# New keys and values of the dilated samples as three more cached rows, by way of DRAM, with one transpose per group

**Profile.** How to read it: one execution, slowest core, us unless ns; L and a number is a source line. 1 busy time by engine, 2 the same in 40 slices (tenths; PEclk the granted TensorE clock), 3 DMA queues, 4 the chain that set the end, 5 groups by cost and what they waited for, 6 DMA issues and landing times. The chain is left out here.

```text
span 2631.0 us, 53824 instructions
## 1 busy us (share of the span) xinstructions
PE 2567.6 (98%) x20841; PEld 2479.6 (94%) x20841; DVE 1601.4 (61%) x2439; ACT 1254.7 (48%) x1948; POOL 195.7 (7%) x307
## 2 busy tenths in 40 slices
PE   7999999999999999999999999998999999999997
PEld 5988988999999999999999998987999999999997
DVE  4556565544565556555654656546777765777766
ACT  5455555433444444443444644435554554554553
POOL 1112111000111111100000001500000000000000
PEclk9999999999999999999999999999999999999999
DMA  6688789667888888866666747954566567666563
GB/s 202 207 266 272 240 254 297 176 180 209 238 233 232 233 232 230 222 193 192 168 178 207 207 131 208 310 172 129 160 176 182 156 187 194 184 184 175 162 186 107
DMA packets 855053, 530.96 MB, mean 202 GB/s; under 512 B 13961, under 2 KB 832065, under 8 KB 854135
## 3 DMA queue, kind: packets, MB, share of 16 engines
q1 hardware_dynamic: 822583, 440.07, 60.8%
q0 software_dynamic: 27312, 86.50, 9.5%
q10 hardware_dynamic: 5032, 2.62, 0.4%
HBM read 499.79 MB, written 33.29 MB: 203 GB/s over the span
## 5 line engine op out<-in xcount | busy, mean ns | idle before, releaser
L572 PE MATMUL bank<-h_hi,weights_hi 128*128 128x264 f32 x4624 | 1338.7, 290 | 16.2 <-DVE h_lo L2767 7.0
L545 DVE TENSOR_TENSOR weights_lo<-weights_raw,weights_hi 128x1024 fp32r<-128x1024 f32 x814 | 959.5, 1221 | 611.3 <-ACT weights_hi L537 611.1
L573 PE MATMUL bank<-h_lo,weights_hi 128*128 128x264 f32 x4624 | 1317.9, 285 | 0.0
L574 PE MATMUL bank<-h_hi,weights_lo 128*128 128x264 f32 x4624 | 1316.8, 285 | 0.0
L572 PEld LDWEIGHTS bank<-h_hi,weights_hi 128*128 128x128 f32 x4624 | 877.3, 190 | 41.9 <-issue 24.4
L537 ACT ACTIVATE weights_hi<-weights_raw 128x1024 fp32r<-128x1024 f32 x814 | 813.7, 1050 | 204.3 <-PE bank L574 196.5
L573 PEld LDWEIGHTS bank<-h_lo,weights_hi 128*128 128x128 f32 x4624 | 878.4, 190 | 2.1 <-issue 1.9
L574 PEld LDWEIGHTS bank<-h_hi,weights_lo 128*128 128x128 f32 x4624 | 873.9, 189 | 0.0
L572 PE MATMUL bank<-y_hi,weights_hi 128*128 128x264 f32 x1232 | 351.7, 285 | 5.0 <-DVE weights_lo L545 2.6
L574 PE MATMUL bank<-y_hi,weights_lo 128*128 128x264 f32 x1232 | 350.3, 284 | 0.0
L573 PE MATMUL bank<-y_lo,weights_hi 128*128 128x264 f32 x1232 | 348.8, 283 | 0.0
(11 more groups left out here) (406 smaller groups left out, 2193.9 us busy)
## 6 DMA issues: line engine op xcount, KB each, us to landing
weights_raw<-in_w_in SPq DMA_DIRECT2D x177, 1024.0 KB, 7.0
weights_raw<-in_w_up SPq DMA_DIRECT2D x88, 1024.0 KB, 5.6
weights_raw<-in_w_down SPq DMA_DIRECT2D x64, 704.0 KB, 4.9
gla_state_sample<-in_state_gla POOLq DMA_DIRECT2D x32, 512.0 KB, 8.5
out_gla_s<-gla_state_sample POOLq DMA_DIRECT2D x32, 512.0 KB, 6.2
weights_raw<-in_w_br_gla SPq DMA_DIRECT2D x16, 1024.0 KB, 6.1
weights_raw<-in_w_mix_out SPq DMA_DIRECT2D x16, 1024.0 KB, 6.2
weights_raw<-in_w_xkv SPq DMA_DIRECT2D x16, 1024.0 KB, 6.7
```

The costliest lines, as they stand in the source:

```text
L545: nc.vector.tensor_tensor(w_lo[:, r, half], raw[:, r, half], w_hi[:, r, half].bitcast(F32), ALU.subtract).then_inc(lo_ready, 1)
L572: nc.tensor.matmul(out, wh, xh, start=first and n == 0, stop=False)
L573: nc.tensor.matmul(out, wh, xl, start=False, stop=False)
L574: mm = nc.tensor.matmul(out, wl, xh, start=False, stop=last and n == len(blocks) - 1)
```

**Old kernel.**

| what | value |
|---|---|
| time, median of 3 runs | 2632.35 us (2630.19 to 2633.02) |
| the profiled execution, span | 2631.0 us |
| granted TensorE clock, mean | 0.993 |
| TensorE busy | 2567.6 us (98%) |
| VectorE busy | 1601.4 us (61%) |
| ScalarE busy | 1254.7 us (48%) |
| GpSimd busy | 195.7 us (7%) |
| moved by DMA | 530.96 MB, mean 202 GB/s |

**Computes.**

```python
def dilated_attn_step(q, kc, vc, dil, n_slots, bias_hj, n_past):   # kc, vc: cache, then the new row
    idx = n_past + jnp.arange(T)[:, None] - jnp.arange(n_slots + 1)[None, :] * dil
    ok = idx >= 0
    kg, vg = kc[:, jnp.maximum(idx, 0)], vc[:, jnp.maximum(idx, 0)]
    s = jnp.einsum('bthe,btjhe->bthj', q, kg) * DIL_HEAD_DIM ** -0.5 + bias_hj[None, None]
    s = jnp.where(ok[None, :, None, :], s, NEG_INF)
    lse = jax.nn.logsumexp(s, axis=-1)
    return jnp.einsum('bthj,btjhe->bthe', jnp.exp(s - lse[..., None]), vg), lse

wts = jax.nn.softmax(jnp.stack(lses, axis=0), axis=0)
y_dil = jnp.sum(wts[..., None] * jnp.stack(outs, axis=0), axis=0)
new_dil.append(jnp.stack([k, v], axis=2))      # the new rows are also outputs
```

**Patch.** Query, key and value of the samples are kept apart from those of the prompt by a second copy, so that one transpose turns the 24 columns of a group. All three are stored to DRAM. The new keys, values and queries of the three groups are then loaded from there as rows 64 to 66 of the third group's key cache, value cache and spread query. VectorE's products with the new keys, the copy of the new values and the diagonals go, and so do TensorE's products with the diagonals.

```diff
-        qkvT = at("qkv", [P, 9, T], R_Z)
+        qkvT = at("qkv", [P, 9, NP], R_Z)
+        qkvsT = at("qkv_of_samples", [P, 9, NS], R_Z + 9216)
+        ROWS = (DSLOTS[0], DSLOTS[1], DSLOTS[2] + 3)
+        NEW = slice(DSLOTS[2], DSLOTS[2] + 3)
+        def new_row(kind, h):
+            return d_qkv[ds(h, 1), kind].rearrange("a g b e -> (a g) b e")
...
+            def v_new_load(h):
+                wait_here(sp, (dq_st, h * 48 + 48))
+                sp.dma_start(vcache[NEW, 2, :, :], new_row(2, h)).then_inc(v_in, 16)
...
                         if j == 3:
                             v_load(h - 1)
+                        if j == 5:
+                            v_new_load(h - 1)
                     if j == 5:
...
                         bias_load(h)
...
```

The first part above is the layout and SyncE's queue; the second, below, is GpSimd, ScalarE, TensorE and VectorE:

```diff
+                pool.dma_start(d_qkv[ds(h, 1), :, g].rearrange("a v b e -> (a v) b e"), qkvs[:, g, :]).then_inc(dq_st, 16)
...
+                pool.dma_start(qspread[0:n, :, :].rearrange("p b e -> p (b e)"), row.to_broadcast([n, NS * E]))\
                     .then_inc(qb_in, 16)
+                if g == 2:
+                    pool.dma_start(qspread[NEW, :, :], new_row(0, h)).then_inc(qb_in, 16)
...
-                    copy(qkvT[:, j, :], bank[p.outs[j]][:, 0:T]).then_inc(evac[p.outs[j]], 1)
+                    copy(qkvsT[:, j, :], bank[p.outs[j]][:, NP:T])
+                    copy(qkvT[:, j, :], bank[p.outs[j]][:, 0:NP]).then_inc(evac[p.outs[j]], 1)
...
                     act.dma_start(kcache[0:n, :, :], src).then_inc(k2_in, 16)
+                    act.wait_ge(dq_st, h * 48 + 48)
+                    act.dma_start(kcache[NEW, :, :], new_row(1, h)).then_inc(k2_in, 16)
...
-                for v in range(3):
-                    mm = turn(bank[7][0:NS, v * P:v * P + P], qkvT[:, 3 * g + v, NP:T], P)
-                mm.then_inc(st(f"qs{g}"), 1)
+                turn(bank[7][0:3 * NS, 0:E], qkvsT[:, 3 * g:3 * g + 3, :].rearrange("p v b -> p (v b)"), P).then_inc(st(f"qs{g}"), 1)
...
-                    for g in range(3):
-                        n = DSLOTS[g]
-                        mm = nc.tensor.matmul(bank[7][0:n, NS * g:NS * g + NS], ssamp[:, g * P:g * P + n],
-                                              ident[0:NS, 0:NS], start=True, stop=True)
+                    nc.tensor.matmul(bank[7][:, 0:NS], ssamp[:, 0:P], ident[0:NS, 0:NS], start=True, stop=True)
+                    for g in (1, 2):
+                        n = ROWS[g]
+                        mm = turn(bank[7][0:n, NS * g:NS * g + NS], ssamp[:, g * P:g * P + n], NS)
...
-                    for g in range(3):
-                        nc.tensor.matmul(bank[3][:, E:E + NS], vnew[:, g, :], pdiag[:, g, :], start=g == 0, stop=False,
-                                         skip_group_check=True)
-                    nc.tensor.matmul(bank[3][:, E:E + NS], dom[:, :], dsel[:, :], start=False, stop=True,
-                                     skip_group_check=True).then_inc(P_DT("pvs"), 1)
+                    nc.tensor.matmul(bank[3][:, E:E + NS], dom[:, :], dsel[:, :], start=True, stop=True)\
+                        .then_inc(P_DT("pvs"), 1)
...
-                n = DSLOTS[g]
-                dve.wait_ge(qb_in, h * 48 + (16 * g + 16))
-                dve.wait_ge(*((k2_in, h * 16 + 16) if g == 2 else (k_in, h * 32 + (16 * g + 16))))
+                n = ROWS[g]
+                dve.wait_ge(qb_in, h * 64 + (16, 32, 64)[g])
+                dve.wait_ge(*((k2_in, h * 32 + 32) if g == 2 else (k_in, h * 32 + (16 * g + 16))))
                 nc.vector.tensor_tensor(kcache[0:n, :, :], kcache[0:n, :, :], qspread[0:n, :, :], ALU.mult)\
...
-                    for g in range(3):
-                        if g:
-                            dve.wait_ge(*V_DT.at(f"nw{g - 1}", h))
-                        nc.vector.tensor_tensor_reduce(out=qk_junk[:, :], in0=qkvs[:, g, 0:E], in1=qkvs[:, g, E:2 * E],
-                                                       scale=1.0, scalar=0.0, op0=ALU.mult, op1=ALU.add,
-                                                       accum_out=snew[:, g:g + 1]).then_inc(V_DT(f"nw{g}"), 1)
-                    dve.wait_ge(*P_DT.at("pvs", h - 1))
-                    nc.vector.tensor_copy(vnew[:, :, :], qkvs[:, :, 2 * E:3 * E]).then_inc(V_DT("vn"), 1)
...
-                    for g in range(3):
-                        nc.vector.tensor_scalar(pdiag[:, g, :], ident[0:NS, 0:NS], ssamp[:, SSEEN + g:SSEEN + g + 1],
-                                                None, ALU.mult).then_inc(V_DT(f"dg{g}"), 1)
```

More of the change, by code:

```diff
@@ L222, in build @@
         pT = at("probs_turned", [P, 3, 384], yt4)
-        qkvs = at("qkv_sample", [NS, 3, 384], yt4 + 4608)
+        qkvs = at("qkv_sample", [3 * NS, 3, E], yt4 + 4608)
         btab = at("bias_table", [P, 3, NP], yt4 + 9216)
         bsamp = at("bias_sample", [NS, 324], yt4 + 12288)
-        qkvT = at("qkv", [P, 9, T], R_Z)
+        qkvT = at("qkv", [P, 9, NP], R_Z)
+        qkvsT = at("qkv_of_samples", [P, 9, NS], R_Z + 9216)
         gates2 = at("gates_pool", [P, 4, T], R_Z + 9504)
@@ L230, in build @@
         ssamp = at("scores_sample", [NS, 324], R_Z + 13728)
-        vnew = at("v_new", [NS, 3, E], R_Z + 15040)
-        qk_junk = at("qk_product", [NS, E], R_Z + 16576)
         sct = at("scores_sample_slots", [P, 3, NS], R_Z + 17088)
@@ L236, in build @@
         dsel = at("sum_of_column_tiles", [P, NS], R_Z + 20832)
-        pdiag = at("new_key_probs", [NS, 3, NS], R_Z + 17280)
-        snew = at("new_key_scores", [NS, 4], R_Z + 17376)
         dst = at("softmax_stats", [P, 8], R_Z + 17392)
@@ L308, in build @@
         d_btab = nc.dram_tensor("scratch_bias_table", [3, 8, P, NP], F32, kind="Internal").ap()
-        d_q = nc.dram_tensor("scratch_dil_q", [8, 3, NS, E], F32, kind="Internal").ap()
+        d_qkv = nc.dram_tensor("scratch_dil_qkv", [8, 3, 3, NS, E], F32, kind="Internal").ap()
         THREE = [0, 1, 2]
@@ L398, in build @@
         A_DT = steps("scalar_dil_tail", "kv2 pt0 pt2 yh se ps0 ps1 om0 om1 om2 om3 yhs")
-        V_DT = steps("vector_dil_tail", "qk2 pt1 m1 sc1 yl nw0 nw1 nw2 vn m2 sc2 sb sbn smx src sn dg0 dg1 dg2 yls")
+        V_DT = steps("vector_dil_tail", "qk2 pt1 m1 sc1 yl m2 sc2 sb smx src sn yls")
         P_DT = steps("tensor_dil_tail", "kv2 qs2 pt0 pt1 pt2 pv sct pst po pvs")
@@ L703, in dil_last @@
                     v_load(7)
+                if j == 4:
+                    v_new_load(7)
             for j in range(DR):
@@ L876, in dil_group @@
                 wait_loop(pool, (V_DT if g == 2 else V_DIL).at(f"qk{g}", h))
-                pool.dma_start(d_q[ds(h, 1), g].rearrange("a b e -> (a b) e"), qkvs[:, g, 0:E]).then_inc(dq_st, 16)
+                pool.dma_start(d_qkv[ds(h, 1), :, g].rearrange("a v b e -> (a v) b e"), qkvs[:, g, :]).then_inc(dq_st, 16)
                 wait_loop(pool, (dq_st, h * 48 + (16 * g + 16)), V_DT.at("m2", h - 1) if g == 0
                           else V_DIL.at("m0", h) if g == 1 else V_DT.at("m1", h))
-                row = d_q[ds(h, 1), g].rearrange("a b e -> a (b e)")
-                pool.dma_start(qspread[:, :, :].rearrange("p b e -> p (b e)"), row.to_broadcast([P, NS * E]))\
+                row, n = d_qkv[ds(h, 1), 0, g].rearrange("a b e -> a (b e)"), DSLOTS[g]
+                pool.dma_start(qspread[0:n, :, :].rearrange("p b e -> p (b e)"), row.to_broadcast([n, NS * E]))\
                     .then_inc(qb_in, 16)
+                if g == 2:
+                    pool.dma_start(qspread[NEW, :, :], new_row(0, h)).then_inc(qb_in, 16)
                 wait_loop(pool, (A_DT if g == 2 else A_DIL).at(f"kv{g}", h))
@@ L889, in dil_group @@
                                        kvtok[:, g, :, m, :]).then_inc(kv_st[g], 16)
-                pool.dma_start(new[:, 0, :, ds(h, 1), :].rearrange("b v a e -> b v (a e)"),
-                               qkvs[:, g, E:3 * E].rearrange("b (v e) -> b v e", e=E)).then_inc(qs_st[g], 16)
+                pool.dma_start(new[:, 0, :, ds(h, 1), :].rearrange("b v a e -> v b (a e)"),
+                               qkvs[NS:3 * NS, g, :]).then_inc(qs_st[g], 16)
                 for s, v in ((kv_st[g], h * (32 if g else 16) + (32 if g else 16)), (qs_st[g], h * 16 + 16)):
@@ L901, in dil_tail @@
                 dil_group(h, 2, G_DT("st2"))
-                wait_loop(pool, V_DT.at("sbn", h - 1))
+                wait_loop(pool, V_DT.at("sb", h - 1))
                 pool.dma_start(bsamp[:, 0:SSEEN + 3], d_sbias[ds(h, 1), 0:SSEEN + 3].to_broadcast([NS, SSEEN + 3]))\
@@ L1200, in dil_tail @@
                     copy(apart[:, 0:2, :], bank[7][:, 0:16].rearrange("p (g b) -> p g b", b=NS)).then_inc(A_DT("ps0"), 1)
-                    copy(apart[0:64, 2, :], bank[7][0:64, 16:24]).then_inc(A_DT("ps1"), 1)
+                    copy(apart[0:ROWS[2], 2, :], bank[7][0:ROWS[2], 16:24]).then_inc(A_DT("ps1"), 1)
                 if k == 7:
@@ L1788, in dil_tail @@
                     pe.wait_ge(*A_DT.at("ps1", h))
-                    pe.wait_ge(*V_DT.at("dg2", h))
```

(30 more changed lines are left out.)

**Predicted.** TensorE was taken to bound the kernel: 0.66, 0.76 and 0.22 us saved make 1.64 per head, 13.1 over eight heads, with no stall expected, giving 2619.5 us, range 2614 to 2632.

**Effect.** The edit cost 0.79% of the run time.

The changed kernel takes 2656.45 us (median of four runs, 2648.40 to 2657.96) against 2632.26 us before (four runs): the ratio is 1.0079, 95% interval 1.0067 to 1.0091. It is slower by about 0.8%, where 0.5% faster was forecast.

The account below looks back on a forecast made before the run.

Parts of the forecast that it names:

- TensorE's saving: Samples' part of each head: fewer transposes (0.66 us), value products (0.76) and probability turns (0.22) save 1.64 us, 13.1 over eight heads.
- The nine more copies per head on ScalarE: ScalarE, each head: nine added copies cost nothing directly, since TensorE bounds the kernel there.
- The length of the hold: SyncE's queue before the sixth weight slot: the new values' load waits for the third group's store, up to 20 us per head.
- the hope that the stores land sooner: Third group's store to DRAM: with the queue empty, stores should land sooner than before; no size given.
- "No stall": Sixth weight slot: weights ready at about 947.6 us, its product starting at 948.5, so no stall expected.
- The rival named in the prediction: Sixth slot 3 us late in seven heads: 21 us lost against 13 gained, 2640 us; slower by over 0.2% given 0.08.

**Why the prediction was wrong.**

**The main cause.** The new load of the values stands in SyncE's queue ahead of a head's sixth weight load and waits for a store that is made late in the head before. The sixth load so leaves about 14 us late (19.6 us after ScalarE's copy of the ninth slot, 5.3 with the new load moved), ScalarE stands still at the split of the sixth slot, the prompt's attention output waits behind that split, and TensorE waits for the output: 17.7 us in seven heads, and the granted clock fell to half in five of them, which cost about 10 us more. With nothing but the load moved three slots later in the queue the kernel took 2619.45 us, 0.59% less than before (interval 0.40% to 0.77%), where the change as made took 2656.45, 0.79% more. So the loss hangs on that place in the queue. Of the 37 us between these two medians the traces show 28 in the seven heads; where the rest lies is in no trace.

**TensorE's saving: right in kind, too small per head.** The prediction said that dropping six of nine small transposes and eight other passes per head saves 1.64 us of TensorE, 13.1 us in all, since TensorE never waits there. With the load moved, a head took 61.61 us against 63.84, so the saving is 2.23 us; 1.36 of it lies between the ninth slot and the next head's third, where 1.20 were reckoned (the three products and two groups' transposes). The starts of one head's small passes in the two traces take the rest apart. The products with the new values and the sum behind them took 0.86 us less (0.76 reckoned), the turn of the probabilities 0.30 (0.22), the three groups' transposes 0.62 (0.66). The last 0.4 us lies in passes whose number did not change, with the passes right behind them: the turns of the scores (0.23) and the products with the cached values (0.20). The nine more copies per head on ScalarE cost nothing, as the prediction said: they are still there in the kernel of 2619.45 us. The stage ended 17.9 us earlier in that kernel's profiled execution. The median gained 13.75, near to the forecast 13.1 partly by luck: the unchanged code behind the stage took 1416.2 us in that execution and 1407.3 in that of the kernel before, and between 1407.3 and 1416.2 in all eight kernels that were profiled, with granted clocks that differ in the same lines of code.

**The length of the hold: right as a bound.** Up to 20 us of hold were read off the trace of before, with the hope that the stores land sooner while the weight loads are held. They did: the third group's store landed within 2.05 us, where the spread that waits for it had followed 4.6 us after it, and the sixth load left about 14 us late. It did not help enough.

**"No stall": the step that failed.** The prediction asked only whether the sixth slot's weights are ready when TensorE multiplies with them, found them ready 0.9 us ahead, and stopped. That answer was even right: with the prompt's output put ahead of the weight split on ScalarE and VectorE, and the loads as late as ever (ScalarE still stood 5.7 to 7.9 us), the kernel took 2622.51 us and TensorE's waits for the output were gone. What was not asked is what else stands behind the split in ScalarE's program. ScalarE takes its instructions in order: the copy of the prompt's output started at 887.15 us, directly behind a split that had waited 7.84 us for its load. The Trainium skill, "TensorE: Matmul & The Clock Gate", section "Architectural detail: the array is 16× 32×32, not 1× 128×128", says that the queues of ScalarE and VectorE are strictly first in, first out; this trace agrees. With the new load moved, the output's low part is ready 4.53 us before TensorE needs it. In all seven heads of the kernel as changed TensorE's wait is what ScalarE stood less these 4.53 us, to 0.01 us: 3.31 us for 7.84 in one head, 1.59 for 6.12 in the next.

**The rival named in the prediction** (the sixth slot late for TensorE in each of seven heads, 2640 us) had the right stretch, the right count of heads and about the right wait per head (2.5 us measured, 3 said), by another way, and left out the clock. The seven heads took 28.2 us more in the changed kernel than with the load moved (459.5 against 7 x 61.61 us): 17.7 are the waits, and the granted clock stood at half for 20.5 us in all, which makes about 10.

**Why the hold was dear in this kernel and cheap in the other.** That the wait alone is the cost was a first explanation, and it fell: the same wait put into the kernel before was to cost 25 to 40 us, and cost 4 (2637.45 us); with a load of the same shape behind it, 6 (2638.93 us). It needs the shorter TensorE work as well. The store chain starts behind the ninth slot at VectorE's pace, while the third slot of the next head now comes sooner: ScalarE copied their products 20.41 us apart in the changed kernel and 21.77 us apart with the wait alone. With TensorE's removed passes put back into the changed kernel, the copies were 21.75 us apart in six of the seven heads, ScalarE stood 3.0 to 8.0 us (6.1 to 7.8 in the change), TensorE's waits fell from 17.7 to 6.3 us, and the kernel took 2638.18 us, 18 us less than the change although TensorE did more. And with the shorter TensorE work and the wait, but without the load behind it, 2643.47 us, against 2619.45 without the wait. The first of the seven heads shows the same within one kernel: its copies are only 20.60 us apart in the three kernels with the long distance, and there TensorE waited longest in each of them (1.63 us with the wait alone, 2.94 with the load behind it, 3.51 with the passes put back). So the saving on TensorE spent the slack that the hold had left; how much of the difference it makes, beside slower loads, was not taken apart.

**What stays open.** In one head of the changed kernel ScalarE stood 5.4 us longer than in a head of the kernel before with the wait alone (7.84 against 2.44): 1.36 by the nearer third slot, 1.5 by a later issue (0.6 of it the new load's), and 2.6 because the sixth load itself took 9.1 us from issue to the split and not 6.5. From issue to split that load took 8.0 to 9.5 us in the seven heads of the changed kernel and of that with the wait alone in it (medians 8.4 and 8.3), and 6.4 to 9.5 us in the three kernels with the long distance (medians 6.6, 6.9 and 7.8). What makes it slower was not tried. The traces of the changed kernel and of that with the wait alone in it are of their shortest executions; the others were 8 to 10 and 4 to 16 us longer and have no trace, so what they add is not shown.

**What to carry to other kernels.**

A wait put into a queue that also feeds weights is to be followed through every engine that takes its work in order: ask not only whether the late data are in time for their reader, but what stands behind the instruction that meets them. Put a load that depends on a late store where the queue passes after that store has landed (three slots later made 2656 into 2619 us). And a saving on the engine that sets the pace uses up the slack of every chain that runs at another engine's pace, so the slack is to be measured in the shorter kernel.

**What the runs showed of the hardware that was not expected.**

Stops of TensorE of 1.97 to 3.18 us were followed by half the granted clock (0.50, the 1.2 GHz level) for 3.4 to 6.8 us in five heads of the changed kernel, so that the 3.07 us stop was followed by 2 us stretches with 11, 11 and 14 matmuls where 19 are usual; after stops of 3.31 and of 1.59 us the clock stayed at 1.00. With the wait alone in the changed kernel, stops of 3.43 and 2.76 us were followed by half the clock, and one of 2.98 us was not. Length alone thus doesn't tell which stop is followed by the lower clock. The Trainium skill, "TensorE: Matmul & The Clock Gate", section "HAM oscillation — how this bites in real kernels", has idle gaps of TensorE followed by the lower clock; the trace of the changed kernel agrees in five of seven cases and not in the other two.

Code that no edit touched, behind the stage, took 1407.3 to 1416.2 us in the eight profiled executions. Such a spread hides a gain of 0.2% in a single run.
